# A two-layer hybrid decoder step: the scan of the recurrent slots later, layer norms centred on VectorE alone, and turned probabilities copied ahead of the exponentials

### What is the reference?

```python
def layer_norm(x, g, b):
    mu = x.mean(-1, keepdims=True)
    var = jnp.square(x - mu).mean(-1, keepdims=True)
    return (x - mu) * lax.rsqrt(var + 1e-5) * g + b

def trunk(x, ...):                      # D = 1024, 512 prompt tokens and 8 x 8 sampled tokens
    # layer 0: window attention with a sink per head; layer 1: RWKV-7 time mixing
    for i in range(2):
        h = swa(x, ...) if i == 0 else rwkv7_time_mix(x, ...)
        x = layer_norm(ALPHA * x + h, ln_g[i, 0], ln_b[i, 0])
        x = layer_norm(ALPHA * x + swiglu(x, w_gu[i], w_down[i]), ln_g[i, 1], ln_b[i, 1])

# attention: softmax over [scores + relative bias, sink], then times v
p = jax.nn.softmax(jnp.concatenate([s, sink], axis=-1), axis=-1)[..., :-1]

# time mixing
xx = concatenate([x_prev, x[:, :-1]]) - x
xr, xw, xk, xv, xa, xg = (x + xx * mix[c] for c in range(6))
r, k, v = xr @ w_rkv[0], xk @ w_rkv[1], xv @ w_rkv[2]
w = -softplus(-(w0 + tanh(xw @ w1) @ w2)) - 0.5          # decay = exp(-exp(w))
a, g = sigmoid(a0 + (xa @ a1) @ a2), sigmoid(xg @ g1) @ g2
# per token: S = S * decay + (S @ -kk) (kk * a) + v k ;  out = S @ r
```

### Which lines change?

Eight edits. In every norm GpSimd no longer centres; VectorE centres three blocks first and the others between the scalings, and the reciprocal root is formed on ScalarE as an exponential of a logarithm, with the table named beforehand. In norm 1 the first mix and its low parts go into the norm's loop, and ScalarE makes the high parts in its own loop. The loads of the small weights and the store of x go from ScalarE's queue to SyncE's: the loads after the first two slabs of r, the store after all of r. In the attention ACT copies turned probabilities ahead of the exponentials of the same step, and GpSimd writes the sink column. In the slots the sigmoids go from chunk 0 to chunk 1, the decays from 1 to 2, and the scan from the end of chunk 0 to the start of chunk 2.

```diff
@@ sync
+            def lora_weights():
+                sp.wait_ge(ev("ln_x"), 2 * KB)
+                sp.dma_start(w1s, ...).then_inc(ev("lora_w_in"), 16)
...
+                sp.dma_start(reset[:], ins["reset"]).then_inc(ev("lora_w_in"), 16)
-            def square(ph, w, x_back=False):
+            def square(ph, w, x_back=False, after_first=None):
...
+                if after_first is not None:
+                    two_slabs(0)
+                    after_first()
-                with nc.sync.Fori(int(x_back), KB // 2) as i:
+                with nc.sync.Fori(int(x_back or after_first is not None), KB // 2) as i:
                     two_slabs(i)
-            for name, c in (("r", 0), ("k", 1), ("v", 2)):
+            square(PH["r"], ins["rwkv_w_rkv"][0, 0], after_first=lora_weights)
+            sp.dma_start(scratch["x"], x[:]).then_inc(ev("x_moved"), 16)
+            for name, c in (("k", 1), ("v", 2)):
                 square(PH[name], ins["rwkv_w_rkv"][0, c])
@@ gpsimd
+            def sink_column(u):
+                qb, G, ip = ATT[u]
+                sc = scores_of(u)
+                if u >= NS_BUF:
+                    pool.wait_ge(ev("pt_mm"), u - NS_BUF + 1)
+                if qb == "s":
+                    out = nc.gpsimd.tensor_copy(sc[:, :, KEYS], sink_s[:].to_broadcast([P, GROUP]))
+                else:
+                    out = nc.gpsimd.tensor_copy(sc[:, :, keys_of(ATT[u])]..., sink[:]...)
+                out.then_inc(ev("sink_in"), 1)
+            pool.wait_ge(ev("setup_taken"), 3)
+            pool.wait_ge(acc_free, PH["qkv"].m1 + 2)
+            for u in range(3):
+                sink_column(u)
             for u, unit in enumerate(ATT):
+                if u >= 1 and u + 2 < len(ATT):
+                    sink_column(u + 2)
...
-            def centre(i_ln):
-                pool.wait_ge(ev("ln_mu"), i_ln + 1)
-                for j in range(KB // 2, KB):
-                    nc.gpsimd.tensor_tensor(x[:, j, :], x[:, j, :], lnw[:, 0, :], ALU.subtract).then_inc(ev("ln_sub"), 1)
@@ scalar, norm
+                nc.scalar.preload_act_table_set("natural_log_exp_and_others")
                 act.wait_ge(ev("ln_var"), i_ln + 1)
-                A(lnw[:, 1, :], lnw[:, 1, :], ACT.Sqrt, bias=const("eps")[:, 0:1]).then_inc(ev("ln_sd"), 1)
-                for j in range(KB):
+                A(lnw[:, 1, :], lnw[:, 1, :], ACT.Ln, bias=const("eps")[:, 0:1]).then_inc(ev("ln_log"), 1)
+                act.wait_ge(ev("ln_log"), i_ln + 1)
+                A(lnw[:, 1, :], lnw[:, 1, :], ACT.Exp, scale=-0.5).then_inc(ev("ln_rsd"), 1)
+                for j in range(KB + 2):
...
+                    if j >= 2 and i_ln == 1:
+                        act.wait_ge(ev("mt"), j - 1)
+                        A(xh[:, j - 2, :], mt[:, j % 2, :], ACT.Copy).then_inc(op_hi, 1)
@@ scalar, attention
             for t in range(U + 5):
+                if 3 <= t <= U + 2:
+                    probs_turned(t - 3)
                 if t < U:
                     exps(t)
                 if t == 1:
                     token_values()
-                if 3 <= t <= U + 2:
-                    probs_turned(t - 3)
@@ scalar, behind norm 1
-            act.wait_ge(ev("ln_x"), 2 * KB)
-            act.dma_start(scratch["x"], x[:]).then_inc(ev("x_moved"), 16)
-            act.dma_start(reset[:], ins["reset"]).then_inc(ev("lora_w_in"), 16)
...
-            mixed_high(0)
             product("r", take_into(rr))
@@ scalar, slots
                     if c == 0:
...
-                        if A1:
-                            sigmoids(i)
                     elif c == 1:
                         if A2:
                             token_major(a, 1, "tkk", "tok_k")
                         if A1:
+                            sigmoids(i)
+                    elif c == 2:
+                        if A2:
+                            level_y(a, 2)
+                        if A1:
                             decays(i)
-                    elif c == 2 and A2:
-                        level_y(a, 2)
@@ vector, norm
-                for j in range(KB // 2):
-                    out = V.tensor_tensor(x[:, j, :], x[:, j, :], mean, ALU.subtract)
-                link(out)
-                dve.wait_ge(ev("ln_sd"), i_ln + 1)
-                link(V.reciprocal(tmp, var))
-                for j in range(KB):
-                    if j >= KB // 2:
-                        dve.wait_ge(ev("ln_sub"), KB // 2 * i_ln + (j - KB // 2 + 1))
-                    V.tensor_tensor(x[:, j, :], x[:, j, :], tmp, ALU.mult).then_inc(ev("ln_hat"), 1)
+                for j in range(3):
+                    less_mean(j)
+                dve.wait_ge(ev("ln_rsd"), i_ln + 1)
+                for j in range(KB + 2):
+                    if j < KB:
+                        scaled(j)
+                    if j + 3 < KB:
+                        less_mean(j + 3)
...
-                    if i_ln == 1 and j >= 1:
+                    if i_ln == 1 and 1 <= j <= KB:
                         shift(j - 1)
+                        V.scalar_tensor_tensor(mt[:, (j - 1) % 2, :], xx[:, j - 1, :], col(R_MIX, j - 1), x[:, j - 1, :],
+                                               ALU.mult, ALU.add).then_inc(ev("mt"), 1)
+                    if i_ln == 1 and j >= 2:
+                        dve.wait_ge(op_hi, KB * OP["r"] + j - 1)
+                        dve.wait_ge(ev("mt"), j - 1)
+                        V.tensor_tensor(xl[:, j - 2, :], mt[:, j % 2, :], xh[:, j - 2, :].bitcast(F32), ALU.subtract
+                                        ).then_inc(op_ready, 1)
@@ vector, attention
-                    V.tensor_copy(sc[:, :, W], sink_s[:].to_broadcast([P, GROUP]))
...
-                    V.tensor_copy(sc[:, :, W]..., sink[:]...)
...
+                dve.wait_ge(ev("sink_in"), u + 1)
                 V.tensor_reduce(stat[:, slot, 0, :], sc, AX_X, ALU.min).then_inc(ev("s_max"), 1)
...
-            mix(operand=(0, 0))
@@ vector, slots
                     if c == 0 and A2:
                         level_first(a)
+                    elif c == 2 and A1:
+                        cumulated(i)
...
-                    if c == 0 and A1:
-                        cumulated(i)
-                    elif c == 1 and A2:
+                    if c == 1 and A2:
                         level_x(a, 1)
```

More of the change, by code:

```diff
@@ L465, in _ @@
             ffn(PH["gu0"], PH["dn0"], 0)
-            def square(ph, w, x_back=False):
+            def lora_weights():
+                sp.wait_ge(ev("ln_x"), 2 * KB)
+                sp.dma_start(w1s, ins["rwkv_w1"].rearrange("a (k p) n -> p (a k) n", p=P)).then_inc(ev("lora_w_in"), 16)
+                sp.dma_start(a1s, ins["rwkv_a1"].rearrange("a (k p) n -> p (a k) n", p=P)).then_inc(ev("lora_w_in"), 16)
+                sp.dma_start(g1s, ins["rwkv_g1"].rearrange("a (k p) n -> p (a k) n", p=P)).then_inc(ev("lora_w_in"), 16)
+                sp.dma_start(wa2[top, :], ins["rwkv_w2"][0]).then_inc(ev("lora_w_in"), 16)
+                sp.dma_start(wa2[low, :], ins["rwkv_a2"][0]).then_inc(ev("lora_w_in"), 16)
+                sp.dma_start(reset[:], ins["reset"]).then_inc(ev("lora_w_in"), 16)
+            def square(ph, w, x_back=False, after_first=None):
                 v = w.rearrange("(k p) n -> p k n", p=P)
@@ L540, in _ @@
             split_low(PH["qkv"])
+            def sink_column(u):
[6 more added lines that the diff above has]
+                else:
+                    out = nc.gpsimd.tensor_copy(sc[:, :, keys_of(ATT[u])].rearrange("p (h i) -> p h i", h=2),
+                                                sink[:].rearrange("p (G h i) -> p G h i", G=2, h=2)[:, G, :, 2 * ip:2 * ip + 2])
+                out.then_inc(ev("sink_in"), 1)
[3 more added lines that the diff above has]
+                sink_column(u)
             for u, unit in enumerate(ATT):
+                if u >= 1 and u + 2 < len(ATT):
+                    sink_column(u + 2)
                 W = WIN if unit[0] == "s" else keys_of(unit)
@@ L549, in _ @@
                                         ).then_inc(ev("probs"), 1)
-            def centre(i_ln):
-                pool.wait_ge(ev("ln_mu"), i_ln + 1)
-                for j in range(KB // 2, KB):
-                    nc.gpsimd.tensor_tensor(x[:, j, :], x[:, j, :], lnw[:, 0, :], ALU.subtract).then_inc(ev("ln_sub"), 1)
             split_low(PH["wo"])
-            centre(0)
             for name in ("gu0", "dn0"):
                 split_low(PH[name])
-            centre(1)
             for name in ("r", "k", "v"):
@@ L656, in _ @@
             split_low(PH["ro"])
-            centre(2)
             for name in ("gu1", "dn1"):
                 split_low(PH[name])
-            centre(3)
         @block.tensor
@@ L1415, in norm @@
             def norm(i_ln, ph, gain, shift_row):
+                nc.scalar.preload_act_table_set("natural_log_exp_and_others")
                 act.wait_ge(ev("ln_var"), i_ln + 1)
```

(46 more changed lines are left out.)

### Where does the old version spend its time?

One profiled execution on the slowest core, in us unless ns is written; L12 is line 12 of the kernel. 1 busy time (PEld: TensorE's weight loads), 2 busy tenths in 40 slices (PEclk: granted clock), 3 DMA queues, 4 the chain that ended last, 5 costly groups with the idle time before them and its releaser, 6 DMA issues.

```text
span 1983.8 us, 46534 instructions
## 1 busy us (share of the span) xinstructions
PE 1702.3 (86%) x20338; PEld 1550.4 (78%) x20338; DVE 668.1 (34%) x903; ACT 685.4 (35%) x1106; POOL 618.3 (31%) x320
## 2 busy tenths in 40 slices
PE   4977869999989965898868888888795999998994
PEld 4965769999989955796647666665495999998994
DVE  2145472222223344304153444433255222222324
ACT  4145334333322122322244445443225333322122
POOL 2323433333333331232142222220133333333331
PEclk8987979999999987999978999999597999999997
DMA  8410122222223213221100001000221222222221
GB/s 248 92 30 1 54 93 64 85 85 85 85 80 88 79 51 115 64 71 47 35 3 14 14 15 26 15 10 10 81 74 43 80 79 85 85 79 83 81 65 48
DMA packets 236120, 125.88 MB, mean 63 GB/s; under 512 B 49211, under 2 KB 233068, under 8 KB 235828
## 3 DMA queue, kind: packets, MB, share of 16 engines
q1 hardware_dynamic: 227202, 108.91, 19.5%
q10 hardware_dynamic: 8786, 14.98, 2.3%
HBM read 116.33 MB, written 12.64 MB: 65 GB/s over the span
## 4 chain that ended last, share of the span: by engine, by line
PE 70%; issue 14%; DVE 8%; POOL 4%; ACT 3%; ACTq 1%; POOLq 0%; DVEq 0%
PE ps L675 52%; POOL wl L537 3%; PE ps L999 1%; PE ps L880 1%; PE ps L989 1%; PE ps L1079 1%; ACT S L1459 1%; DVE xl L2047 1%; DVE x L1888 1%; PE ps L1090 1%; POOL x L555 1%; DVE mf L2041 1%; DVE S L1972 1%; PE ps L1069 1%; PE ps L913 1%
## 5 line engine op out<-in xcount | busy, mean ns | idle before, releaser
L537 POOL TENSOR_TENSOR wl<-raw,wh 128x1024 fp32r<-128x1024 f32 (+1 forms) x172 | 452.8, 2634 | 832.3 <-ACT wh L1347 832.3
L675 PE MATMUL ps<-xh,wh 128*128 128x288 f32 x2112 | 457.4, 298 | 92.1 <-DVE xl L2047 40.0
L1347 ACT CAST wh<-raw 128x1024 fp32r<-128x1024 f32 (+1 forms) x172 | 190.2, 1108 | 816.3 <-PE ps L675 816.3
L675 PE MATMUL ps<-xl,wh 128*128 128x288 f32 x2112 | 454.0, 297 | 0.0
L675 PE MATMUL ps<-xh,wl 128*128 128x288 f32 x2112 | 453.2, 296 | 0.0
L675 PEld LDWEIGHTS ps<-xh,wh 128*128 128x128 f32 x2112 | 341.9, 190 | 99.8 <-issue 83.4
L675 PEld LDWEIGHTS ps<-xl,wh 128*128 128x128 f32 x2112 | 343.0, 190 | 0.0
L675 PEld LDWEIGHTS ps<-xh,wl 128*128 128x128 f32 x2112 | 342.5, 190 | 0.0
L675 PE MATMUL ps<-hh,wh 128*128 128x288 f32 x704 | 152.8, 299 | 11.3 <-DVE hl L1919 11.3
L1914 DVE TENSOR_TENSOR lnw<-lnw,ps 128x576 f32<-128x576 f32 x44 | 33.2, 754 | 383.7 <-PE ps L675 366.6
L675 PE MATMUL ps<-hl,wh 128*128 128x288 f32 x704 | 152.3, 298 | 0.0
(11 more groups left out here) (330 smaller groups left out, 2244.2 us busy)
## 6 DMA issues: line engine op xcount, KB each, us to landing
raw<-in_ffn_w_gu SPq DMA_DIRECT2D x88, 512.0 KB, 3.8
raw<-in_ffn_w_down SPq DMA_DIRECT2D x32, 704.0 KB, 4.5
raw<-in_rwkv_w_rkv SPq DMA_DIRECT2D x24, 512.0 KB, 3.6
raw<-in_attn_w_qkv SPq DMA_DIRECT2D x24, 256.0 KB, 3.7
raw<-in_attn_w_o SPq DMA_DIRECT2D x32, 128.0 KB, 2.9
raw<-in_rwkv_w_o SPq DMA_DIRECT2D x8, 512.0 KB, 3.7
spread<-table ACTq DMA_DIRECT2D x1, 3072.0 KB, 14.5
x_kept<-x ACTq DMA_DIRECT2D x1, 2304.0 KB, 8.2
```

The costliest lines, as they stand in the source:

```text
L537: nc.gpsimd.tensor_tensor(wl[:, s, 0:ph.kb, :], raw[:, s, 0:ph.kb, :], wh[:, s, 0:ph.kb, :].bitcast(F32), ALU.subtract).then_inc(raw_free, 1)
L675: out = mm(ps[:, 2 * a + b, 0:TH], w[:, s, k, :], o[:, k0 + k, t0:t0 + TH], start=(first and k == 0 and w is wh and o is high), stop=(last ...
L1347: nc.scalar.copy(wh[:, s, 0:ph.kb, :], raw[:, s, 0:ph.kb, :]).then_inc(hi_done, 1)
```

### How long did it take before?

| | before |
|---|---|
| median of 3 runs | 1992.39 us (1989.69 to 1993.96) |
| profiled execution | 1985.63 us, span 1983.8 us |
| TensorE matmul busy | 1702.3 us (86%) |
| VectorE busy | 668.1 us (34%) |
| ScalarE busy | 685.4 us (35%) |
| GpSimd busy | 618.3 us (31%) |
| granted TensorE clock, mean | 0.922 |
| chain that ended last | PE 70%, issue 14%, DVE 8%, POOL 4%, ACT 3% |

### Did it help?

New time over old: 0.9727, so faster.

The changed kernel takes 1941.45 us (median of 4 runs, 1931.73 to 1942.81), the kernel before on the same chip 1993.18 us (4 runs): ratio 0.9727, 95% interval 0.9687 to 0.9767. That is 51.7 us less; the forecast was 28 us less, 1964 us, with 1942 to 1986 as its range. The profiled execution after took 1942.81 us, with a span of 1941.0 us, which is 42.8 us under the span before.

The account below looks back on a forecast made before the run. The prediction took TensorE (86% busy) to bound the kernel, so only its waits could give time: norms 15 + slots 8 + attention 5 = 28 us, 1992.4 to 1964.4 us; 8 in 10 between 1942 and 1986.

Parts of the forecast that it names:

- Attention: Attention: TensorE waits 19.3 us for copied probabilities; copying first and sink column off VectorE may give 5 us, rest returning as later exponentials.
- Slots: Recurrent slots: scan two chunks later gains 8 of the 18.9 us TensorE waits for the chain copy the scan holds up.
- The way to the other side: Slots: late scan and decays cost 4 us in nine slots, 36 us, attention gains nothing: 2013 us; slower given 0.07.
- Norms 0, 2 and 3: These norms: first operand about 6 us earlier, last about 4; gains of 4 us each for 0 and 2, 3 for 3.
- the forecast's own terms: Norms: reciprocal of 3.75 us and four centring passes of 1.70 us dropped; three passes (2.4 us) ahead of the first block.
- Norm 1: Norm 1: last operand some 8 us earlier by VectorE's passes, but only 4 us taken because of the small weights' queue.
- the third weight slab: Norm 1: small weights go out after the norm on this slab's queue, so only 4 us is taken.

### Why was the prediction right in its direction and wrong in its size?

The change made the kernel 51.7 us faster, from 1993.18 to 1941.45 us, because it shortened three places in which TensorE waited for work on other engines or for its order: the norms (22.8 us with the norm edits alone), the recurrent slots (14.8 us with the slot moves alone) and the attention (11.8 us with the copy of the turned probabilities ahead of the exponentials alone). The forecast named these three and their mechanisms, and sized all of them too small: 15, 8 and 5 us.

**Attention: the step that failed most.** The forecast took 5 of TensorE's 19.3 us of waits for the copy of the turned probabilities, and let the rest return as later exponentials. The rest did not return so. ScalarE had been standing 38.4 us in this stage for VectorE's minimum, in 14 waits ahead of the exponentials; with the copy ahead of them it still stood 22.8 us there, so the copy went for the most part into idle time. And the wait on TensorE was only the visible end of a loop: minimum, exponentials, copy, transposes, values, next scores, next minimum. With the order of the copy changed alone, the wait for it fell by 8.0 us, from 19.3 to 11.3, but the stage by 13.7 us, from 97.7 to 84.0. After the whole change it took 80.7 us in one profile and 83.9 in another, so what the sink column on GpSimd adds is not shown; alone it left the kernel's time at a ratio of 0.9987 (0.9962 to 1.0011). A term that the forecast did not have is TensorE's busy time: 71.0 us before and 64.4 with the copy first, for the same products, while the mean granted clock of the stage went from 0.81 to 0.86. Only part of that belongs to the order of the copy: in the kernels that copy last the same products took 66.9 to 72.6 us, at 0.78 to 0.84. TensorE's idle time fell beyond any spread, from 26.4 to 29.4 us in those kernels to 17.6 to 19.6 us.

**Slots: right mechanism, half the size.** The forecast took 8 of the 18.9 us that TensorE waited for VectorE's chain copy. The wait fell to 3.9 us, and the stage by 14.5 us in the two traces; over all profiles it took 414.5 to 420.0 us with the scan moved and 427.7 to 434.5 us without. The term that failed is the share of the wait that was counted. The long ones among these waits were VectorE standing about 3 us for the sigmoid, which itself waited for a table load of 1.28 us, and then scanning for 1.4 us, with the copy for the chain behind. The chain did not give the gained time back. The place of the scan on VectorE is the cause: with the sigmoids left in their old place and the scan moved, together with the decay exponentials that read it, the slots still took 417.7 us, and TensorE's wait for the chain copy was 3.5 us.

**The way to the other side** that the forecast feared, decay exponentials too late for the chain, showed up only off the path: GpSimd waited 42.1 us for them in place of 30.5 over the same 320 us, and of TensorE's waits there the one that grew most, for ScalarE's copy `sac` in the chain, went from 1.9 to 4.8 us. What delayed that copy is not shown; it is 2.9 us, and the forecast had feared 36.

**Norms 0, 2 and 3: near in size, in part by luck.** The forecast was 4, 4 and 3 us; the traces show 4.6, 4.6 and 4.7. A centring pass took 0.75 us once GpSimd no longer ran beside it, against 1.70, and passes overlap, one every 0.67 us. The first operand behind norm 0 came 8.5 us sooner after the copy of the mean (15.8 and 7.3 us), not 6; the forecast's own terms, 3.75 us of reciprocal and four passes of 1.70 us less 2.4 us, come to 8.15 us. The last operand came 7.0 us sooner (27.3 and 20.3 us), not 4, and 2.4 us of that went back ahead of the copy of the mean, which leaves the 4.6 us. That loss was not foreseen: GpSimd, no longer waiting to centre, now splits the next weights just when VectorE adds the last squares for the mean square. The whole change, norm 0, VectorE:

```profile
256.02 2.84 DVE L1887 TENSOR_TENSOR lnw<-lnw 128x576 f32<-128x576 f32 x1
```

and GpSimd beside it:

```profile
255.48 2.77 POOL L552 TENSOR_TENSOR wl<-raw,wh 128x1024 fp32r<-128x1024 f32 x1 [3.57 <-ACT wh L1371]
```

With GpSimd idle, in the kernel before, that addition took 0.76 us:

```profile
271.92 0.76 DVE L1865 TENSOR_TENSOR lnw<-lnw 128x576 f32<-128x576 f32 x1
```

TensorE's wait for the sums of norms 0, 1 and 2 grew from 2.6 to 4.7 us each. Its waits for them over the whole span (total us, times, longest us), before:

```profile
PE ps L729 <- DVE lnw L1865: 10.2, 4, 2.6
```

and after:

```profile
PE ps L753 <- DVE lnw L1887: 16.5, 4, 4.7
```

The Trainium skill, page "SBUF — State Buffer", section "Who interferes with whom", says that a VectorE instruction with two SBUF inputs contends with a GpSimd instruction that reads SBUF; both are of that kind here, and the 2.84 against 0.76 us agree.

**Norm 1: 7.2 us, forecast 4.** The last operand came 15.4 us sooner after the copy of the mean (49.8 and 34.4 us), where the forecast had 8, chiefly because ScalarE no longer issued a store and loads for 11 us before the high part of the first mix, behind which VectorE had stood 8.8 us; that is the step of norm 1 that the forecast sized too small. Of that, 2.6 us were lost in the sums ahead, as above, and 5.6 us between the last operand and the end of r. The forecast expected a loss from the third weight slab, late on the queue of the small weights; it came, as a wait of 2.1 us with a lower clock behind it, and with the third and fourth slabs loaded ahead 2.4 us came back in one trace. For the remaining 3.2 us the traces show the clock: with one block of the operand in about 3.3 us TensorE stood 0.8 to 2.1 us ahead of each and was at a granted clock of 0.53 for 6 us behind the last operand, where the kernel before, with a block every 1.5 us, had reached 1.00 by then. The Trainium skill, page "TensorE: Matmul & The Clock Gate", Part 1, section "What's actually happening", describes a half-rate default that activity releases; the 0.53 and then 1.00 agree with its two levels of 1.2 and 2.4 GHz. In those 6 us it began 28 products; at the 55 in 7 us of the kernel before they take 3.6 us, so the clock is worth about 2.4 of the 3.2 us, an estimate from these counts. That the clock explains them was not tried by an experiment.

**The range.** The measured 1941.45 us lies just under the 1942 us at which the range ended: with 5 taken of 19.3 us in the attention, 8 of 18.9 us in the slots, and 4 of the forecast's own 8 us in norm 1, the sum was low throughout, and the range was laid around it.

### What carries over to other kernels?

When an engine works its program in order and an instruction whose input is ready stands behind one whose input is late, moving it ahead can be worth more than the wait that another engine shows: here the wait for the copy fell by 8.0 us and the stage by 13.7. Follow the loop that runs through the instruction, and ask which engine stands idle where the work would go; ScalarE's 38.4 us of waits stood in the trace of the kernel before. If that engine is idle there, do not discount the gain without a row that shows who will pay, and look at TensorE's clock beside it. When work leaves an engine, look at what that engine does next and which neighbour it then disturbs.

### What did the runs show of the hardware that was not expected?

From the third weight slab on, the 2016 matmuls of the gate and up products took 262.4 or 269.1 us at a granted clock of 1.00 in both cases, 0.130 or 0.133 us each: 262.4 in the first feed-forward of the kernel before and of the kernel with the scan moved and the sigmoids left in chunk 0, about 269 in the first feed-forward of the whole change and of the other runs, and in the second feed-forward of all. So two profiles can differ by 6.7 us in a stage whose code is the same; stages, not spans, have to be compared. Nothing here shows the cause.

The issue of a load can hold an engine for microseconds. Behind a store of 2.3 MB and loads of 548 and 256 KB on ScalarE's queue, in the kernel before (start us, us, queue, line):

```profile
755.11 3.65 ACTq L1519 DMA_DIRECT2D lnw<-in_rwkv_a  x1
758.79 3.87 ACTq L1520 DMA_DIRECT2D lnw<-in_rwkv_g  x1
```

The same two loads on SyncE's queue, without that store ahead of them, after:

```profile
744.65 0.58 SPq L471 DMA_DIRECT2D lnw<-in_rwkv_a  x1
745.28 0.85 SPq L472 DMA_DIRECT2D lnw<-in_rwkv_g  x1
```

The queue and what stood ahead on it changed together here; which of the two held the issue, no run tells apart.
